# Token shift of four tiles on GpSimd, and openings of the dense stages in other banks and another VectorE order

### What is the reference?

```python
def swiglu(h, w_gate, w_up, w_down):
    return (jax.nn.silu(h @ w_gate) * (h @ w_up)) @ w_down
...
x = x + 0.5 * swiglu(rms_norm(x, W['ffn1_norm'][l]), W['ffn1_w_gate'][l], W['ffn1_w_up'][l], W['ffn1_w_down'][l])
h = rms_norm(x, W['mix_norm'][l])
proj = h @ W['w_in'][l]
...
xin, gb, gc, z, q, k, v, gates = jnp.split(proj, [o1, o2, o3, o4, o5, o6, o7], axis=-1)
...
x = x + merged @ W['w_out'][l]
x = x + 0.5 * swiglu(rms_norm(x, W['ffn2_norm'][l]), W['ffn2_w_gate'][l], W['ffn2_w_up'][l], W['ffn2_w_down'][l])
```

```python
z_prev = jnp.concatenate([shift_state[:, None].astype(z.dtype), z[:, :-1]], axis=1)
zm = z + (z_prev - z) * mu
```

### Which lines change?

**In the z stage** the four early tiles are shifted by GpSimd with buffers of its own (`early0`, `early1`). GpSimd has the last step in two instructions (scaling by `mu`, then addition), so a tile takes eight instructions there instead of seven.

**In an opening** the plain pair's left tile goes to `D[1]`. B11 of the plain pair now waits for the last-but-one evacuation of the step before (`before[0]`), B12 for the last (`before[1]`), and the merge's two banks trade places. The second pair's B11 no longer waits for `g2`.

**VectorE's order in an opening**: the three block sums come ahead of the reciprocals; the right tile's evacuation comes directly behind the low part of B11; the gate tile's evacuation moves behind the low part of T2 (`plain_rest`). In `ffn10` three of the four low parts of S move there as well, and ScalarE makes the first high part of S ahead of the root.

In sample attention loops over `each` are added; `each` is 1 here.

```diff
@@ plain_pair
-        E, D = core.E[1], core.D[0]
-        banks = ((E, "B11", 0), (D, "B12", 0), (E, "B21", 4), (D, "B22", 4))
+        left, right = core.D[1], core.D[0]
+        banks = ((left, "B11", 0), (right, "B12", 0), (left, "B21", 4), (right, "B22", 4))
         for n, (out, name, c0) in enumerate(banks):
-            if name == "B12" and self.before is not None:
-                pe.wait_ge(V.sem, V.at(self.before))
+            if n < 2 and self.before is not None:
+                pe.wait_ge(V.sem, V.at(self.before[n]))
@@ turn
-        pe.wait_ge(V.sem, V.at(f"g2_{p - 1 if second else p - 2}"))
+        if not second:
+            pe.wait_ge(V.sem, V.at(f"g2_{p - 2}"))
         self.product(pe, p, "B11", "A11", self.y(p), True)
@@ plain_act
+        if not carried:
+            core.sums_hi(act, 0, self.A, self.G, tag)
         core.stat_act(act, tag, self.A, self.Q)
...
-        for q in range(3 if carried else 0, 4):
+        for q in range(3 if carried else 1, 4):
@@ plain_dve
+        self.open_pair(dve, p + 1)
         core.stat_dve(dve, tag, self.next_tag, self.A, V, self.Q, 0)
         core.stat_dve(dve, tag, None, self.A, V, self.Q, 1)
         ahead()
-        self.open_pair(dve, p + 1)
-        dve.wait_ge(self.Q.sem, self.Q.at(f"usedB21_{p}"))
+        dve.wait_ge(self.Q.sem, self.Q.at(f"usedB22_{p}"))
         dve.wait_ge(V.sem, V.at(f"{tag}rstd1"))
-        V.did(dve.tensor_tensor(two(gate), core.E[1][:, :, 0:NH], two(core.rstd[:]), ALU.mult), f"g2_{p}")
-        for q in range(3 if carried else 0, 4):
...
-        dve.wait_ge(self.Q.sem, self.Q.at(f"usedB22_{p}"))
         if scaled:
             V.did(dve.tensor_tensor(two(up), core.D[0][:, :, 0:NH], two(core.rstd[:]), ALU.mult), f"c12_{p}")
         else:
             V.did(dve.tensor_copy(two(up), core.D[0][:, :, 0:NH]), f"c12_{p}")
+        ahead()
+        core.sums_lo(dve, 3 if carried else 0, self.A, V, tag)
+
+    def plain_rest(self, dve, carried, gate):
...
+        for q in range(4 if carried else 1, 4):
+            core.sums_lo(dve, q, self.A, self.V, self.tag)
+        self.V.did(dve.tensor_tensor(two(gate), core.D[1][:, :, 0:NH], two(core.rstd[:]), ALU.mult), f"g2_{p}")
@@ Merge (and the same swap at its other uses of D)
-            self.products(pe, f"br{n}", self.y_hi[b], self.y_lo[b], core.D[n % 2], True, True,
+            self.products(pe, f"br{n}", self.y_hi[b], self.y_lo[b], core.D[1 - n % 2], True, True,
@@ project_shifted, GpSimd
+                pool.wait_ge(self.loads[1], 16)
+                A.wait(pool, "state")
+                for i in range(Z_EARLY):
+                    c, d = Z_LEFT + i, early[i % 2]
...
+                    G.did(pool.tensor_copy(last[:, c, 0:1], zc[:, TP - 1:TP]))
+                    G.did(pool.tensor_copy(last[:, c, 1:], zc[:, TP + TS - 1:NT:TS]))
+                    G.did(pool.tensor_tensor(d[:, 1:TP], zc[:, 0:TP - 1], zc[:, 1:TP], ALU.subtract))
...
+                    G.did(pool.tensor_scalar(d[:], d[:], self.vec[:, c + mu0:c + mu0 + 1], None, ALU.mult), f"moved{i}")
+                    G.wait(pool, f"moved{i}")
+                    G.did(pool.tensor_tensor(zc, zc, d[:], ALU.add), f"shifted{i}")
@@ project_shifted, VectorE
-                dve.wait_ge(self.loads[1], 16)
                 A.wait(dve, "state")
-                for i in range(Z_EARLY):
-                    shift_early(i)
-                V.own(dve)
```

More of the change, by code:

```diff
@@ L274, in pair @@
         else:
-            w.freed[0], w.freed[1], w.freed[2], w.freed[j22] = f"t1_{p}", f"loT1_{p}", f"t4_{p}", f"loB22_{p}"
+            b11 = f"loB11_{p}" if p == self.first + 1 else f"t1_{p}"
+            w.freed[0], w.freed[1], w.freed[2], w.freed[j22] = b11, f"loT1_{p}", f"t4_{p}", f"loB22_{p}"
         self.at[p] = (n11, n12, n21, n22, j22)
@@ L466, in plain_act, with plain_dve @@
             ahead()
-    def plain_dve(self, dve, carried, gate, up, scaled):
+    def plain_dve(self, dve, carried, up, scaled):
         core, V, tag, p = self.core, self.V, self.tag, self.first
@@ L567, in __init__ @@
         self.sends = len(weights.loads)
-        self.after = f"ev{tag}1_{KD - 1}"
+        self.after = (f"ev{tag}1_{KD - 2}", f"ev{tag}1_{KD - 1}")
     def down(self, h, j, b):
@@ L709, in vector @@
                 if h == q == 0:
-                    self.plain_dve(dve, carried, gate[:], self.up[:], False)
+                    self.plain_dve(dve, carried, self.up[:], False)
                     continue
@@ L722, in vector @@
                     ahead()
+                    if q and not h:
+                        self.plain_rest(dve, carried, last_gate[:])
                 self.sum_t4(dve, p)
@@ L854, in scale @@
             V.did(dve.tensor_tensor(out, out, r[:, t], ALU.mult))
-        self.plain_dve(dve, carried, self.tile(self.first, 0), self.tile(self.first, 1), True)
+        self.plain_dve(dve, carried, self.tile(self.first, 1), True)
         for p in range(self.first + 1, self.first + self.pairs):
@@ L868, in vector @@
                 ahead()
+                self.plain_rest(dve, carried, self.tile(self.first, 0))
             self.sum_t4(dve, p)
@@ L910, in __init__ @@
         self.sends.append(len(weights.loads))
-        self.after = f"evm{KD - 2}"
+        self.after = (f"evm{KD - 2}", f"evm{KD - 1}")
         self.tag = "merge"
@@ L948, in tensor @@
                 r = slice(4 * b, 4 * b + 4)
[L949 removed]
+                self.products(pe, f"out{j}_{b}", self.m_hi[:, r, :], self.m_lo[b], core.D[1 - j % 2], b == 0, b == 1,
                               (lambda i, b=b: pe.wait_ge(V.sem, V.at(f"mlo{4 * b + i}"))) if j == 0 else None)
@@ L1913, in sample_attention @@
         halves = 2 * Z_EARLY
-        assert halves == NB
+        each = halves // NB
+        assert halves == each * NB
         new_at, back_at = 448, 256
@@ L1970, in z_store @@
                     sp.dma_start(self.z_d[:, u, :], stage[u % 2][:]).then_inc(self.f_stored[u % 2], 16)
-                z_load(0)
+                for k in range(each):
+                    z_load(k)
                 ck = io["cache_k"].rearrange("l g t m d -> t (l g) (m d)")
@@ L1986, in _ @@
                     page_loads(page[b], cv, values(b), vload[b % 2])
-                    if b + 1 < halves:
-                        z_load(b + 1)
+                    for k in range(each * (b + 1), min(each * (b + 2), halves)):
+                        z_load(k)
                     if b + 2 < NB:
@@ L1992, in _ @@
                         page_loads(page[b + 2], ck, kp[b % 2], kload[b % 2])
-                    if b >= 2 and b % 2 == 0:
-                        z_store(b // 2 - 1)
+                    if b and b * each % 2 == 0:
+                        z_store(b * each // 2 - 1)
                 Q.wait(sp, f"pv{NB - 2}")
@@ L2034, in turn_keys @@
                         Q.did(tr, f"kturn{b}_{n}")
-                        if b:
+                        for _ in range(each if b else 0):
                             next(z_part)
@@ L2081, in _ @@
                     else:
-                        for _ in range(2 * 4):
+                        for _ in range(2 * 4 * each):
                             next(z_part)
@@ L2122, in _ @@
                 keys(0)
-                z_split(act, 0)
+                for k in range(each):
+                    z_split(act, k)
                 for b in range(NB):
@@ L2129, in _ @@
                         keys(b + 1)
-                        z_split(act, b + 1)
+                        for k in range(each * (b + 1), each * (b + 2)):
+                            z_split(act, k)
                     else:
@@ L2187, in _ @@
                 V.did(dve.scalar_tensor_tensor(e0[:], comb[:, 1, :], self.nlam[:], comb[:, 0, :], ALU.mult, ALU.add))
-                z_rest(dve, 0)
+                for k in range(each):
+                    z_rest(dve, k)
                 for b in range(NB):
@@ L2208, in _ @@
                         keys(b + 1, (4, 6))
-                        z_rest(dve, b + 1)
-                        if b % 2:
-                            z_out(b // 2)
+                        for k in range(each * (b + 1), each * (b + 2)):
+                            z_rest(dve, k)
+                        if (b + 1) * each % 2 == 0:
+                            z_out((b + 1) * each // 2 - 1)
                     else:
@@ L2236, in project_shifted @@
         diff = [tile(f"diff{i}", [P, NT]) for i in range(2)]
+        early = [tile(f"early{i}", [P, NT]) for i in range(2)]
         win = io["w_in"].rearrange("l (c p) n -> p (l c) n", p=P)
```

38 lines of the change are left out of this document (14 added, 24 removed).

### What did one profiled run look like?

The page is one execution under the profiler, slowest core; times in us unless marked ns, Lnnn a source line. Parts: engine busy times, 40 slices in busy tenths (PEclk is TensorE's granted clock), DMA queues, the critical chain, the costliest instruction groups (busy, mean ns, idle before and its releaser), DMA issues. The chain is left out here.

```text
span 3549.7 us, 78700 instructions
## 1 busy us (share of the span) xinstructions
PE 3362.1 (95%) x31594; PEld 3181.7 (90%) x31594; DVE 2386.4 (67%) x4012; ACT 1493.1 (42%) x2780; POOL 522.8 (15%) x672
## 2 busy tenths in 40 slices
PE   6999999988899989999999999998988998999998
PEld 5999998878887789999999999987887887999998
DVE  6949687645555567949787696865554555688593
ACT  5525444342333344525454454433413333455353
POOL 2101103300122202101110011051002221021010
PEclk9999999999999999999999999999999999999999
DMA  2323333385111152323323333334931112523232
GB/s 83 95 86 96 87 114 120 111 282 163 49 41 42 31 188 81 90 86 94 90 84 92 88 94 107 95 111 157 314 89 41 44 44 70 161 82 94 86 90 84
DMA packets 532086, 359.59 MB, mean 101 GB/s; under 512 B 38530, under 2 KB 479788, under 8 KB 530706
## 3 DMA queue, kind: packets, MB, share of 16 engines
q1 hardware_dynamic: 506656, 338.74, 31.2%
q10 hardware_dynamic: 25074, 15.91, 1.6%
HBM read 323.70 MB, written 30.87 MB: 100 GB/s over the span
## 5 line engine op out<-in xcount | busy, mean ns | idle before, releaser
L248 DVE TENSOR_TENSOR slot_lo<-block,slot_hi 128x512 fp32r<-128x512 f32 (+1 forms) x540 | 371.6, 688 | 281.0 <-ACT slot_hi L237 279.9
L237 ACT ACTIVATE slot_hi<-block 128x512 fp32r<-128x512 f32 (+1 forms) x540 | 333.1, 618 | 433.2 <-PE dense L597 257.4
L595 PE MATMUL dense<-ffn_a_hi,slot_hi 128*128 128x288 f32 x1408 | 416.8, 296 | 0.0
L596 PE MATMUL dense<-ffn_a_lo,slot_hi 128*128 128x288 f32 x1408 | 415.4, 295 | 0.0
L597 PE MATMUL dense<-ffn_a_hi,slot_lo 128*128 128x288 f32 x1408 | 414.0, 294 | 0.0
L237 ACT ACTIVATE slot_hi<-sum 128x512 fp32r<-128x512 f32 x318 | 201.2, 633 | 287.9 <-PE dense L379 162.1
L597 PEld LDWEIGHTS dense<-ffn_a_hi,slot_lo 128*128 128x128 f32 x1408 | 265.2, 188 | 0.0
L596 PEld LDWEIGHTS dense<-ffn_a_lo,slot_hi 128*128 128x128 f32 x1408 | 264.3, 188 | 0.0
L595 PEld LDWEIGHTS dense<-ffn_a_hi,slot_hi 128*128 128x128 f32 x1408 | 263.8, 187 | 0.0
L377 PE MATMUL extra<-h_hi,slot_hi 128*128 128x288 f32 x848 | 251.1, 296 | 12.8 <-DVE proj L483 2.9
L1265 PE MATMUL dense<-h_hi,whi 128*128 128x288 f32 x768 | 260.0, 339 | 3.3 <-DVE attn_vtok L1641 3.0
(11 more groups left out here) (492 smaller groups left out, 9519.2 us busy)
## 6 DMA issues: line engine op xcount, KB each, us to landing
block<-in_ffn_w_gate_dram SPq DMA_DIRECT2D x176, 256.0 KB, 3.3
raw<-in_w_in_dram SPq DMA_DIRECT2D x68, 512.0 KB, 4.1
page<-in_cache_v_dram SPq DMA_DIRECT2D x128, 256.0 KB, 5.6
block<-in_ffn_w_down_dram SPq DMA_DIRECT2D x96, 256.0 KB, 2.9
page<-in_cache_k_dram SPq DMA_DIRECT2D x96, 256.0 KB
block<-in_ffn_w_up_dram SPq DMA_DIRECT2D x88, 256.0 KB, 3.0
block<-in_w_in_dram SPq DMA_DIRECT2D x72, 256.0 KB, 3.0
block22a<-in_ffn_w_up_dram SPq DMA_DIRECT2D x48, 256.0 KB, 3.2
```

Of the source, the lines that this page charges most:

```text
L237: self.A.did(act.activation(out, tile, ACT.Copy), f"hi{key}")
L248: self.V.did(dve.tensor_tensor(lo, tile, hi.bitcast(F32), ALU.subtract), f"lo{key}")
L595: pe.matmul(o, w_hi[:, c - lo, :], self.a_hi[:, c, t], start=(c == 0), stop=False)
L596: pe.matmul(o, w_hi[:, c - lo, :], self.a_lo[:, c, t], start=False, stop=False)
```

### What were the times without the change?

| | |
|---|---|
| timed runs | 3550.02, 3560.35, 3559.66 us, median 3559.66 |
| profiled execution | 3551.45 us, its span 3549.7 us |
| mean granted TensorE clock | 0.983 |
| TensorE busy | 3362.1 us, 95% of the span |
| VectorE busy | 67% |
| ScalarE busy | 42% |
| GpSimd busy | 15% |

### Faster or slower?

The edit saved 0.92% of the run time.

The changed kernel took 3523.58 us (median of four runs, 3522.86 to 3524.24) where the kernel before took 3554.84 in the same comparison; the ratio is 0.9908, with a 95% interval of 0.9892 to 0.9924, so 27 to 38 us less. Forecast were 3532 and a range of 3521 to 3547.

A forecast was written before the change was run, and what follows sets the result against it. TensorE, busy 95% of the span, was taken as the bound, so only its waits could return. Openings 14.1 plus z stage 9 made 23.1 us, taken from 3555.4, the mean of four executions: 3532 us, range 3521 to 3547.

The forecast's parts named there:

- The openings' 14.1 us: Six openings: T1 starts earlier, read from the end of VectorE's list, 14.1 us in all.
- the dip in ffn10: ffn10's opening: TensorE may run T1 at half its clock, 1.6 us more, of which half was charged.
- the six terms: T1's earlier start per opening: ffn21 1.6 us, ffn20 2.5, ffn11 3.5, proj0 2.0, proj1 2.0, ffn10 2.5.
- One sign: Openings: if the prediction is right, TensorE shows no idle before B11 over 1 us.
- The trio: Openings: three block sums on VectorE ahead of the reciprocals cost 1.93 to 3.84 us; 2.6 taken, one colliding with GpSimd.
- The seven operations: Openings: VectorE's evacuations, low parts and T4's sum behind the block sums keep their price of 5.29 us in another order.
- ffn10's ScalarE step: ffn10's opening: S's high part waits for GpSimd until 44.40, so the root ends at 47.77, 2.1 us later.
- The half-clock T1: ffn10's opening: after waits of over 1 us TensorE may run T1 at half clock, 1.6 us; half charged.
- z's 9 us: z stage, two layers: 7.1 us of wait and 2.8 of clock return, less 1 for GpSimd reading SBUF.
- The exclusion rival: z stage: GpSimd and VectorE exclude one another for whole instructions, gain falls to 6 to 15 us, 3540; chance 0.14.

The follow-up runs named there:

- banks_only: The kernel before with only the change's banks (plain pair's left tile in D[1]), VectorE's order as before: 3556.02 us, ratio 1.0001.
- after_again: The changed kernel run once more, unedited: 3523.88 us, ratio 0.9912 against the kernel before.
- openings_only: The changed kernel with the old z stage (shift on VectorE), openings as changed: 3539.48 us, ratio 0.9960 against the kernel before.
- lean_b: lean_a with the low part of S given to GpSimd in the three carried SwiGLU openings: 3526.13 us, ratio 0.9915 against the kernel before.
- order_only: The kernel before with the change's VectorE order and old banks, gate tile evacuated right behind the low part of B11: 3547.25 us, ratio 0.9979.
- split_recip: The changed kernel with the second reciprocal moved behind T1's low part in the SwiGLU openings: 3530.94 us, ratio 0.9935 against the kernel before.
- lean_a: The changed kernel, SwiGLU openings reordered: one block sum ahead of both reciprocals, gate tile's evacuation behind T1's low part: 3525.54 us, ratio 0.9914 against the kernel before.
- z_only: The kernel before with only the z stage changed (four early tiles on GpSimd): 3543.26 us, ratio 0.9959.
- sums_late: The changed kernel with the three block sums put back behind the low part of B11: 3530.70 us, ratio 0.9934 against the kernel before.
- pool_slow: The changed kernel with eight more scalings in each of GpSimd's four shifted tiles: 3582.34 us, ratio 1.0075 against the kernel before.

### Why was the prediction right?

- **TensorE waits for VectorE's list and not for the bank.** Shown by `banks_only`: the wait moved from B11 to B21 and the time stayed.
- **The total.** In the profiles the span is 27.3 us shorter. 11.9 of that stand in the openings up to the third pair, and 9.4 in the z stage (3.7 of wait in each layer, 2.0 of clock behind it in the second): 21.3 where the prediction had 23.1. The other 6 us lie where nothing was edited, some 5 of them in one stretch of the recurrence at a lower clock (last section). By the medians the gain is 31, 8 more than forecast and 2 to 3 us from the end of the range. So the two parts were priced to about 2 us, the surplus was not foreseen, and that the time stayed inside the range is in part luck.
- **The openings' 14.1 us.** T1 came 15.2 us earlier and 13.8 with the dip in ffn10, 11.9 at the third pair. Alone the openings measured 15.4, but 3.7 of the difference between the two profiles stands in the stretches from the z stage to the next norm. Five of the six terms were within 0.4 us at T1. The prediction read T1's start from the end of VectorE's list, and that held in all six openings: in the changed kernel T1 starts 0.05 to 0.06 us behind the low part of its weights. Before, it came 1.3 to 2.6 us behind it. In ffn20 that low part is, in the changed kernel (T1 at 1400.81) and before (T1 at 1417.23):

```profile
1400.07 0.68 DVE L248 TENSOR_TENSOR slot_lo<-block,slot_hi 128x512 fp32r<-128x512 f32 x1
```

```profile
1414.29 0.69 DVE L248 TENSOR_TENSOR slot_lo<-block,slot_hi 128x512 fp32r<-128x512 f32 x1
```

  Counted from the plain pair's end, this low part ends no earlier than before in ffn20 and ffn21 (6.8 us both times), 0.8 earlier in ffn11 and the projections, and 1.9 in ffn10. Most of the gain is that TensorE no longer trails the list: the right tile's evacuation, which B21 waits for, now stands directly behind the low part of B11, so B21 and T2 run while VectorE is still busy with the rest. One sign failed: B11 still idles 1.57 us in ffn20 and ffn21, over the 1 us named.
- **The trio.** Taken at 2.6 us, one colliding; in ffn20 it took 3.15 (1.29, 1.29 and 0.69), two colliding, since GpSimd is delayed as well and stays longer. The seven operations took 5.08 where 5.29 was charged; together this makes the 0.3 to 0.4 us by which ffn20, ffn11 and ffn21 were worse than forecast.
- **ffn10's ScalarE step failed.** The prediction let the high part of S wait for GpSimd until 44.40. That row is the last of GpSimd's second set; the first set, which the high part waits for, ended four instructions earlier, at 40.66. The high part ran at 41.76, ahead of the table load, and the root ended 0.35 us later than before and not 2.1. The trio, with three collisions, ended at 46.33 and hid even that, and T1 came at 60.94, 0.9 ahead of the forecast. The half-clock T1 came in full.
- **z's 9 us.** The mechanism held: no gap, no half clock behind it, GpSimd at 6.7 us per tile, VectorE's loss inside its slack. The size was too small: alone it measured 11.7, and `after_again` lies 15.6 below `openings_only`. The wait (3.7 in each layer by the same matmuls of both kernels) and the clock behind it (2.0 where 2.8 was charged) make 9.4; the rest is in the last section.
- **The exclusion rival did not come, though its rule is right.** The Trainium skill ("SBUF — State Buffer", section "Who interferes with whom") calls the port pair that VectorE shares with GpSimd "an exclusive lock", and says that a VectorE instruction with two SBUF inputs contends with a GpSimd instruction that reads SBUF; `lean_b` agrees. The prediction set against it that 0.6 us was half a GpSimd instruction. That was a misreading: the delay is what remains of the GpSimd instruction when VectorE comes, and `lean_b` shows it whole. The rival's price failed: it let every operation meet a fresh GpSimd instruction, and two of three per product did at most.

### What carries over to other kernels?

When a wait names a buffer, look at what the releasing engine does next: if its list is what is late, another buffer moves the wait and brings nothing (`banks_only`), and a different order of the list does help (`order_only`). Bring an order's gain to account a few steps further on, where the next consumer of the postponed step stands; `split_recip` and `lean_a` were early at T1 and gave it back at T3 and at the third pair. Work could go to an idle engine here at no price that TensorE saw, since it was through before its stage ended and the reads that it shared delayed VectorE by less than its slack. Not tested is the plainer rival of leaving the shift on VectorE, one tile per product behind the first evacuation: a tile's shift takes 1.9 us there (four from 854.10 to 861.64 before), and the prediction's estimate of the slack in a product is 2.4.

### What had not been expected

The stretch from the z stage's start to the next norm, in us, and the low-clock stretches in the recurrence differ between kernels more than the wait does. Layer 0 took 537.3 to 538.6 in all seven profiles with the shift on GpSimd and the same stage lengths (`z_only`, the changed kernel twice, `sums_late`, `split_recip`, `lean_a`, `lean_b`), and 545.0 to 549.4 in the four with the shift on VectorE. 3.7 us of it are the wait, in all four. Three of those four have a stretch at a lower clock some 300 us into it, in the recurrence, that none of the seven has. Here it is in the kernel before (columns as above), and then the same work in the changed kernel:

```profile
1150.00:1160.00 10.00, 8.67 (x126) 7.18 (x124) 2.46 (x5) 1.49 (x5) 1.61 (x1) 0.78 0.29 87
1160.00:1170.00 10.00, 10.00 (x59) 7.42 (x60) 2.90 (x4) 2.14 (x4) 2.97 (x3) 0.70 0.01 2
```

```profile
1141.00:1161.00 20.00, 19.31 (x235) 15.42 (x234) 9.08 (x14) 6.45 (x12) 5.64 (x4) 1.00 0.20 55
```

Twenty us at 0.78 and 0.70 cost some 5 us, and no edit touches this place. TensorE's short pauses ahead of it are alike but for the last, 1.06 us before and 0.42 in the changed kernel; that pause does not decide it, since `lean_a` has 0.99 without a fall and `banks_only` 0.69 with one. Nor does the engine that shifts: `openings_only` has VectorE's shift and no such stretch, and `pool_slow`, with GpSimd's shift but a stage 26 us longer, has one (0.74 over 1170 to 1190). That the place in time decides is a guess: one of the seven profiles (`z_only`, layer 1) has such a stretch elsewhere. The spread of the runs goes with the clock as well, though where those runs lost it was not recorded. The 35 runs of before have mean granted clocks of 0.975 to 0.984, the ten of the changed kernel 0.985 to 0.987. The longest run of `openings_only`, 3554.21 us, had a mean granted clock of 0.979, the shortest, 3536.37, one of 0.985; 0.006 of 3540 us is 21 us, where the two are 18 apart. So a part of the measured gain does not stand beside a removed wait in the trace, and what brought it is not shown; with such stretches of 5 us coming and going a single profile is good to about that much.
